# Hybrid decoder step, two layers: the sampled states' additions read 128 rows in place of 32

## The edit

The matmuls of the three additions read all 128 rows of their operands. The keys' tiles are cleared by GpSimd, so their rows 32 to 127 are zero, and the writers of the keys (and of `Dg`, which shares its place with `kdec`) wait for the clear. The spread values move to a part of the arena that the prompt's stage has filled with finite numbers, so that zero times those is zero; `kqx`, `hqx` and `mqx` take the place in `tokp` that they leave.

```diff
@@ -968,9 +968,12 @@
         return bc(col.unsqueeze(2), col.shape[0], H, n)
 
     m.top = m.arena
-
-
     padded = m.take(6, H, T)
+
+    m.top = m.arena + 3 * H * P
+    ux = m.take(nseq, H * DKG)
+    hx = m.take(H, nseq, DKH)
+    vx = m.take(H, nseq, DKM + 1)
     mq, mqw, hq, hqe = (padded[:, i] for i in range(4))
     lq = [padded[:, 4], padded[:, 5]]
     t4 = lambda: m.take(H, T)
@@ -1013,14 +1016,10 @@
     if sample:
 
 
-        kqx = m.take(H, nseq, 2, T)
-        hqx, mqx = m.take(2, nseq, 2, T), m.take(2, nseq, 2, T)
+        kqx = m.view(m.tokp_at + 2 * nseq * DKG, H, nseq, 2, T)
+        hqx, mqx = (m.view(m.tokp_at + i * nseq * P, 2, nseq, 2, T) for i in (4, 5))
         mnum, hnum = m.take(H, DKM + 1), m.take(H, DKH)
-        ux = m.take(nseq, H * DKG)
         end_w = m.take(2, nseq)
-
-        hx = m.view(m.tokp_at + 2 * nseq * DKG, H, nseq, DKH)
-        vx = m.view(m.tokp_at + 2 * nseq * DKG + H * nseq * DKH, H, nseq, DKM + 1)
         seqcol = m.c("seq_of_column").rearrange("p (b t) -> p b t", b=nseq)
         seqrow = m.c("seq_of_row", T)
     M0, M1, H0, H1, G0, G1, G2, G3 = m.bank
@@ -1189,6 +1188,7 @@
             act.wait_ge(sig["gd_u"], 1)
             act.copy(flat(u[0:T]), G1[0:T, :]).then_inc(sig["u_ready"], 1)
             act.wait_ge(sig["hg_k_turned"], 1)
+            act.wait_ge(sig["keys_cleared"], 2)
             act.copy(hkdT[0:T, :], H1[0:T, 0:2 * P]).then_inc(sig["hg_kT"], 1)
             act.wait_ge(sig["u_ready"], 1)
             spread(range(4))
@@ -1222,6 +1222,7 @@
 
                 pool.memset(padded, 0.0).then_inc(sig["padding"], 1)
                 pool.memset(vS[:, :, 1], 0.0).then_inc(sig["v_padding"], 1)
+                pool.memset(kdec, 0.0).then_inc(sig["kdec_cleared"], 1)
                 pool.wait_ge(sig["padding"], 1)
             pool.wait_ge(sig["gates_taken"], 1)
             mul(ug[0:T], over_heads(upto), per_head(gg, T)).then_inc(sig["gd_ug"], 1)
@@ -1252,6 +1253,8 @@
                     mul(kqx[:, h, :, 0], bc(kd[:, h].unsqueeze(1), P, nseq, T), seqcol)
                     x = mul(kqx[:, h, :, 1], bc(qd[:, h].unsqueeze(1), P, nseq, T), seqcol)
                 x.then_inc(sig["gd_x"], 1)
+                for x in (mks, hkdT):
+                    pool.memset(x, 0.0).then_inc(sig["keys_cleared"], 1)
                 pool.wait_ge(sig["gd_x"], 1)
 
             def ml_mask():
@@ -1316,6 +1319,7 @@
                 dve.wait_ge(sig["norm_ready"], 1)
                 mul(kn, gt(4, 8), sqk).then_inc(sig["gd_kn"], 1)
             dve.wait_ge(sig["gd_drows"], 1)
+            dve.wait_ge(sig["kdec_cleared"], 1)
             tt(Dg[0:T], G2[0:T, 0:W].rearrange("p (h t) -> p h t", h=H), per_head(dcol[0:T, 0:4], T), ALU.subtract
                ).then_inc(sig["gd_D"], 1)
             dve.wait_ge(sig["gd_D"], 1)
@@ -1426,6 +1430,7 @@
 
             def ml_keys():
                 dve.wait_ge(sig["ml_k_turned"], 1)
+                dve.wait_ge(sig["keys_cleared"], 2)
                 dve.wait_ge(sig["ml_kw"], 1)
                 mul(heads(mks[0:T, :]), heads(M0[0:T, 0:2 * P]), per_head(kw[0:T], DKM)).then_inc(sig["ml_ks"], 1)
 
@@ -1768,8 +1773,8 @@
                     if i >= 2:
                         pe.wait_ge(sig["ml_state"], i - 1)
                     for odd, half in HALVES:
-                        mm = pe.matmul((M0, H1)[i % 2][half, 0:4 * n1], mks[0:T, j * P + 64 * odd:j * P + 64 * odd + 64],
-                                       vx[0:T, 2 * j + odd, 4 * q:4 * q + 4].rearrange("p b n -> p (b n)"),
+                        mm = pe.matmul((M0, H1)[i % 2][half, 0:4 * n1], mks[:, j * P + 64 * odd:j * P + 64 * odd + 64],
+                                       vx[:, 2 * j + odd, 4 * q:4 * q + 4].rearrange("p b n -> p (b n)"),
                                        start=True, stop=True)
                     mm.then_inc(sig["ml_delta"], 1)
 
@@ -1785,8 +1790,8 @@
                         pe.wait_ge(sig["u_ready"], 1)
                     if i >= 3:
                         pe.wait_ge(sig["gd_state"], i - 2)
-                    pe.matmul((G3, G0, G1)[i % 3][:, :], kdec[0:T, h],
-                              ux[0:T, 4 * q:4 * q + 4, h * DKG:(h + 1) * DKG], start=True, stop=True
+                    pe.matmul((G3, G0, G1)[i % 3][:, :], kdec[:, h],
+                              ux[:, 4 * q:4 * q + 4, h * DKG:(h + 1) * DKG], start=True, stop=True
                               ).then_inc(sig["gd_delta"], 1)
 
             def hg_additions():
@@ -1794,8 +1799,8 @@
                 pe.wait_ge(sig["ml_state"], H)
                 for j in range(2):
                     for odd, half in HALVES:
-                        mm = pe.matmul((H1, M0)[j][half, :], hkdT[0:T, j * P + 64 * odd:j * P + 64 * odd + 64],
-                                       hx[0:T, 2 * j + odd].rearrange("p b n -> p (b n)"), start=True, stop=True)
+                        mm = pe.matmul((H1, M0)[j][half, :], hkdT[:, j * P + 64 * odd:j * P + 64 * odd + 64],
+                                       hx[:, 2 * j + odd].rearrange("p b n -> p (b n)"), start=True, stop=True)
                     mm.then_inc(sig["hg_delta"], 1)
 
             inverse(1, 0)
```

## What the kernel has to compute

```python
# mLSTM, per head and sequence: state 64 x 64 and a normaliser of 64
C_new = w_c * C + einsum('bhsd,bhse->bhde', ks, vc)
n_new = w_c * n + sum(ks, axis=2)
# gated delta rule: state 128 x 128
S_new = exp(dl) * S + einsum('bhsd,bhse->bhde', kc * exp(dl - d), u)
# HGRN2: state 64 x 64
S_new = exp(bl) * S + einsum('bhsc,bhse->bhce', kc * exp(bl - bc), ic)
```

## Where the time went without the edit

| | |
|---|---|
| median of 3 runs | 1974.97 us (1974.41 to 1976.78) |
| the profiled execution's own time | 1972.25 us |
| its span | 1970.5 us |
| TensorE matmuls busy | 1763.4 us, 89% |
| TensorE weight loads busy | 1681.1 us, 85% |
| VectorE busy | 913.5 us, 46% |
| ScalarE busy | 830.7 us, 42% |
| GpSimd busy | 98.1 us, 5% |

### Profiler output for the unedited kernel

How to read it: one execution, slowest core, us unless ns; L and a number is a source line. 1 busy time by engine, 2 the same in 40 slices (tenths; PEclk the granted TensorE clock), 3 DMA queues, 4 the chain that set the end, 5 groups by cost and what they waited for, 6 DMA issues and landing times. The chain is left out here.

```text
span 1970.5 us, 35425 instructions
## 1 busy us (share of the span) xinstructions
PE 1763.4 (89%) x13446; PEld 1681.1 (85%) x13446; DVE 913.5 (46%) x1960; ACT 830.7 (42%) x1860; POOL 98.1 (5%) x165
## 2 busy tenths in 40 slices
PE   5999968878879999999889998788688799999995
PEld 5999957775679999999879997687658799999995
DVE  5275257756552222244363823666662522223354
ACT  5235555655243333333242355455542433333332
POOL 0020110003000000000002011000300000000000
PEclk8999999986789999999989999999669899999997
DMA  5322000003653323322042210000329223323211
GB/s 171 90 81 68 9 5 1 1 1 74 131 106 98 88 85 86 105 81 75 2 146 80 82 44 4 1 1 1 71 71 142 80 85 86 90 85 112 72 35 46
DMA packets 128706, 132.80 MB, mean 67 GB/s; under 512 B 32630, under 2 KB 95522, under 8 KB 128584
## 3 DMA queue, kind: packets, MB, share of 16 engines
q1 hardware_dynamic: 128584, 131.22, 25.1%
HBM read 121.53 MB, written 9.66 MB: 67 GB/s over the span
## 5 line engine op out<-in xcount | busy, mean ns | idle before, releaser
L307 PE MATMUL bank<-arena 128*128 128x272 f32 (+4 forms) x3488 | 1013.7, 291 | 32.2 <-DVE arena L414 14.7
L309 PE MATMUL bank<-arena 128*128 128x272 f32 (+4 forms) x3488 | 1011.0, 290 | 0.0
L308 PE MATMUL bank<-arena 128*128 128x272 f32 (+4 forms) x3488 | 1006.4, 289 | 0.0
L307 PEld LDWEIGHTS bank<-arena 128*128 128x128 f32 (+1 forms) x3488 | 655.2, 188 | 39.2 <-issue 25.3
L308 PEld LDWEIGHTS bank<-arena 128*128 128x128 f32 (+1 forms) x3488 | 656.2, 188 | 3.0 <-issue 2.1
L309 PEld LDWEIGHTS bank<-arena 128*128 128x128 f32 (+1 forms) x3488 | 655.8, 188 | 0.9
L351 DVE TENSOR_TENSOR arena<-sbuf,arena 128x512 fp32r<-128x512 f32 x296 | 201.2, 689 | 350.2 <-ACT arena L347 350.0
L347 ACT CAST arena<-sbuf 128x512 fp32r<-128x512 f32 x296 | 180.6, 622 | 352.2 <-PE bank L309 304.0
L2943 DVE TENSOR_TENSOR arena<-sbuf,arena 128x544 fp32r<-128x544 f32 x88 | 63.8, 724 | 143.2 <-ACT arena L2887 143.2
L2887 ACT CAST arena<-sbuf 128x544 fp32r<-128x544 f32 x88 | 56.9, 647 | 163.2 <-PE bank L309 160.0
L347 ACT CAST arena<-arena 128x512 fp32r<-128x512 f32 (+1 forms) x128 | 77.7, 622 | 112.7 <-PE bank L309 104.4
(11 more groups left out here) (374 smaller groups left out, 1794.0 us busy)
## 6 DMA issues: line engine op xcount, KB each, us to landing
sbuf<-in_w_gate_up SPq DMA_DIRECT2D x176, 256.0 KB, 3.1
arena<-in_w_in SPq DMA_DIRECT2D x96, 256.0 KB, 2.8
sbuf<-in_w_down SPq DMA_DIRECT2D x88, 256.0 KB, 2.6
arena<-in_w_in SPq DMA_DIRECT2D x32, 260.0 KB, 2.6
sbuf<-in_w_out SPq DMA_DIRECT2D x32, 256.0 KB, 4.8
sbuf<-in_state_gdn_S SPq DMA_DIRECT2D x8, 512.0 KB, 6.2
out_s_S<-sbuf SPq DMA_DIRECT2D x8, 512.0 KB
arena<-in_x_prompt SPq DMA_DIRECT2D x4, 512.0 KB, 7.4
```

The lines of the kernel that those rows point to most:

```text
L307: pe.matmul(out, wH, hH, start=first, stop=False)
L308: pe.matmul(out, wH, hL, start=False, stop=False)
L309: return pe.matmul(out, wL, hH, start=False, stop=last)
```

## Timing with the edit

Faster: a run takes 0.83% less time than it did.

The kernel with the change takes 1955.58 us, the median of 12 runs (1950.82 to 1967.06); the kernel before, run beside it, takes 1972.88 us, the median of 12 (1968.39 to 1978.63). The ratio is 0.9917, 95% interval 0.9898 to 0.9936, and the gain between the medians 17.3 us.

A forecast was written before the change was run, and what follows sets the result against it. The prediction took TensorE at half clock to bound the sampled states' additions. From 1974.97 us it subtracted 15 for two layers' additions and added 0.5 for clears, giving 1960.5 us, range 1957 to 1969.

The forecast's parts named there:

- TensorE sets the pace there and runs at half clock: Sampled states' additions, end of sample stage: TensorE busy 2.00 of 2.00 us on 32 rows, granted 0.50, 1.2 GHz.
- The clock stays at 2.4 GHz on 128 rows, zeros or not: In the additions, 128-row matmuls, 96 rows zero in the keys, keep full clock; TensorE's share becomes about 8.9 us.
- The named way to no gain: In the additions, clock follows data, zeros count as idle, 0.50 remains: about 1976 us; chance of within 0.2% was 0.10.
- The clock dips at the start and comes back late: In-between case for the additions: the clock falls at first and recovers late, giving about 1967 us; no separate chance given.
- 10.9 us in place of 18.4, the work of VectorE and that of TensorE, 8.9 us each, overlapping: Additions' stretch: both engines' work overlaps over three banks, first product and last addition uncovered; saves 7.5 us a layer.
- 0.25 us a layer for the clears: Three added GpSimd clears per layer take about 1.0 us, of which 0.25 us was put on the path.
- Nothing more from the clock in the output projection: TensorE idles before the output projection, so no further clock gain was expected there.
- its first term: Starting time of the kernel before, 1974.97 us, from which the forecast subtracted the gain.

## Review

### Why the prediction was right in its mechanism, and a little short in its size

The main cause of the gain is TensorE's clock in the sampled states' additions: with 128 rows in place of 32 the granted clock there rose from 0.50 to 1.00, and the stretch from the first delta-rule product to the last addition fell from 18.43 to 10.55 us in layer 1 and from 18.28 to 10.55 in layer 2. With all of the change kept and only the row count put back to 32, the stretch took 18.20 and 18.43 us and the kernel's time was 1.0009 of the one before (95% interval 0.9984 to 1.0035): the places, clears and waits gave nothing.

- "TensorE sets the pace there and runs at half clock": right. In the kernel before it was busy 2.00 of 2.00 us at 0.50, that is 1.2 GHz, and VectorE waited 1.02 us ahead of six of its ten additions in layer 1 (not of each, as the prediction has it: the other waits were 0 to 1.22 us). The Trainium skill ("TensorE: Matmul & The Clock Gate", section "What's actually happening") says that the clock follows how busy TensorE has been recently. By that rule alone the additions before would have been granted the full clock; the trace shows 0.50, so the rule is incomplete here and the rows have to be looked at too.
- "The clock stays at 2.4 GHz on 128 rows, zeros or not": right. The named way to no gain was that the clock follows the data. With zeros in the delta rule's spread values on the cleared rows as well, its products still had 1.00 and 593 ns a record, against 1056 ns in the kernel before; for the mLSTM and HGRN2 products this was not tried. The same page of the Trainium skill (section "Why this matters for your kernels") says that a single matmul on 32 rows takes the same time as one on 128. The traces agree at an equal clock (an HGRN2 record of 512 columns took 587 ns on 32 rows, in the kernel that widened the delta rule's products alone, and 592 ns on 128, both at 1.00), and not in this long stretch, where the two were granted different clocks.
- "The clock dips at the start and comes back late", the way to a smaller gain: did not come. It came in the kernel in which only the delta rule's products had 128 rows: there, behind the mLSTM products on 32 rows, they ran at 0.50 for some 6 us in layer 1 and some 3 in layer 2, and the stretch took 13.20 and 12.24 us. The change avoids it by widening the mLSTM products too.
- "10.9 us in place of 18.4, the work of VectorE and that of TensorE, 8.9 us each, overlapping": nearly right, 10.55. The two keep step, as the sum assumed: TensorE waited 0.28 us for a bank, and VectorE 0.15 to 0.33 us ahead of each of its last three additions. There is some luck in it: VectorE was busy 9.7 us and not 8.9, since the sum left out a third normalisation of 0.85 us; it ran during the first product, in time that the sum had counted as uncovered.
- "0.25 us a layer for the clears": too much. The clears took 1.07 us of GpSimd's time in layer 1, but from the stage's start to the first mLSTM product it was 34.04 and 34.60 us before, 34.61 and 34.05 after. No cost shows, as far as can be told where the two layers of one trace differ by 0.6.
- "Nothing more from the clock in the output projection": right. The clock fell again in the 6.9 us between the stage and the projection's first matmul, which started at 0.50.

The step that failed is the sum and the range drawn around it. The sum was 1974.97 - 15 + 0.5 = 1960.5, its range began at 1957.0, and the time was 1955.58: 4.9 us less than the sum. Of these, 2.1 us are its first term: 12 runs of the kernel before put it at 1972.88, not at the 1974.97 of three. The other 2.8 us are gain, 17.3 us between the medians in place of 14.5, and the two traces show where 2.1 of them lie. The stretch from the first delta-rule product to the last addition gave 15.6 us in both layers instead of 15. The clears, charged with 0.5, showed no cost. And the sum put the mLSTM products ahead of that stretch at nothing, though the change widens them as well: from the first of them to the first delta-rule product it took 3.15 and 2.81 us before and 2.58 and 2.57 after, 0.8 us less. The last 0.2 lie behind the additions, where nothing was changed, and the remaining 0.7 cannot be told from scatter. The range was too narrow below for such a sum: its lower edge lay 3.5 us under the centre, while runs of the kernel before lay between 1968.39 and 1978.63 and a later set of 13 had its median at 1969.38.

### What to carry to other kernels

Read the granted clock of a stretch, not only whether TensorE is busy: a stretch that is busy all the time at 0.50 has up to half its time to give, as far as the next engine can follow (here VectorE was busy 9.7 of the 10.55 us that were left of 18.43). Where a product there reads few rows, reading 128 with zeros in one operand and finite numbers in the other costs a few small clears (three here, 1.07 us a layer on GpSimd, none of it visible in the time) and may buy the full clock; 64 rows bought nothing here. Include the short products just ahead of the long ones, since a clock that has fallen takes some microseconds to come back: left on 32 rows, they cost 2.65 and 1.69 us of the stretch here.

### What the runs showed of the hardware

In these additions, which keep TensorE busy for 10 to 18 us, the granted clock went with the rows that the matmuls read, whatever the rows held: 32 and 64 rows gave 0.50, 128 rows 1.00, with 96 rows of zeros in one operand or, for the delta rule, in both. Where between 64 and 128 it turns was not tried. A short piece of work on 32 rows does not pull the clock down at once: the HGRN2 products, 2 us long, kept 1.00 and 587 ns on 32 rows when they came right behind products on 128, and had 0.50 and 1056 ns behind products on 32. And the clock stayed at 1.00 for a further 2 us of no TensorE work at all behind the additions, from 492 to 494 us, before it fell.
